# Loading the activations in two tiles, splitting the first weights inside the first norm, storing the result in quarters

### What does this kernel compute?

```python
def rmsnorm(x, g):
    xf = x.astype(jnp.float32)
    y = xf * lax.rsqrt(jnp.mean(xf * xf, axis=-1, keepdims=True) + EPS)
    return (y * g.astype(jnp.float32)).astype(x.dtype)

def swiglu_half_step(h, g, w1, w3, w2):
    u = rmsnorm(h, g)
    return h + FFN_HALF * ((jax.nn.silu(u @ w1) * (u @ w3)) @ w2)
```

### What was edited?

The load of x becomes two transfers of one token tile each, counted on two semaphores, and the norm's squares wait for their own tile. The wait for constants and vector table moves from the head of each engine's program to the first place that reads them. In the first stage ScalarE makes `w_hi` of slot 0 between the two turned quarters that it moves, and of slots 1 and 2 behind the second; VectorE makes `w_lo` of slots 0 and 1 ahead of `u_lo`, and of slot 2 behind it. TensorE runs 12 filler products of zeros (128 x 512, bfloat16) ahead of the first transposes, 4 more between the transposes of the two tiles, and 4 behind the last transposes. Each quarter of `h` is stored as soon as it is updated.

```diff
-        def lead_scalar(act, stage):
-            for slot, ring_stage in LEAD.get(stage, ()):
+        def lead_scalar(act, stage, some=slice(0, None)):
+            for slot, ring_stage in LEAD.get(stage, [])[some]:
                 make_hi(act, slot, ring_stage, 0)
...
         def norm_scalar(act, s):
             m, split = norm_no[s], s in SPLIT_STAGES
             act.preload_act_table_set(LOG_AND_EXP)
-            act.wait_ge(S("in_loaded"), 32)
             for q in range(4):
                 tt = q // 2
-                act.wait_ge(S("h_loaded"), 16)
+                act.wait_ge(S(("h_loaded", "h_moved")[tt]), 16)
...
+            act.wait_ge(S("in_loaded"), 32)
             to = u_t if s in PLAIN_STAGES else u_hi
             turned_at = TURNED_OF.get(s, TURNED)
             for q in (1, 3):
...
                 ins.then_inc(S("u_turned"), 1)
+                if s == stages[0]:
+                    lead_scalar(act, s, slice(0, 1) if q == 1 else slice(1, None))
...
             else:
+                if s == stages[0]:
+                    dve.wait_ge(S("in_loaded"), 32)
                 turned(0, u_hi)
                 rows(1)
                 turned(2, u_hi)
                 dve.drain()
+                if s == stages[0]:
+                    lead_vector(dve, s, slice(0, 2))
                 for q in (0, 2, 1, 3):
                     lo(q)
...
         def norm_tensor(pe, s):
-            calm = s in (stages[0], "attn")
-            if not calm:
+            calm = s == "attn"
+            if s == stages[0]:
+                pe.wait_ge(S("pool_setup"), 1)
+                keep_busy(pe, 12)
+                pe.wait_ge(S("in_loaded"), 32)
+            elif not calm:
                 keep_busy(pe, 8)
             for q in range(4):
                 if q == 2 and not calm:
...
                 mm.then_inc(S("norm_turned"), 1)
+            if s == stages[0]:
+                keep_busy(pe, 4)
...
-            sp.dma_start(h[:, :, :], io["x"].rearrange("(a p) d -> p a d", p=P)).then_inc(S("h_loaded"), 16)
+            rows_in = io["x"].rearrange("(a p) d -> p a d", p=P)
+            sp.dma_start(h[:, 0, :], rows_in[:, 0, :]).then_inc(S("h_loaded"), 16)
+            sp.dma_start(h[:, 1, :], rows_in[:, 1, :]).then_inc(S("h_moved"), 16)
...
-            sp.wait_ge(S("h_updated"), 4 * len(sums) + 1)
-            sp.dma_start(io["out"].rearrange("(a p) d -> p a d", p=P), h[:, :, :]).then_inc(S("out_stored"), 16)
-            sp.wait_ge(S("out_stored"), 16)
+            rows_out = io["out"].rearrange("(a p) d -> p a d", p=P)
+            for q in range(4):
+                sp.wait_ge(S("h_updated"), 4 * len(sums) - 2 + q)
+                sp.dma_start(rows_out[:, q // 2, (q % 2) * 512:(q % 2 + 1) * 512], half_of(h, q)).then_inc(S("h_moved"), 16)
+            sp.wait_ge(S("h_moved"), 16 + 4 * 16)
```

More of the change, by code:

```diff
@@ L2708, in _ @@
                     norm_scalar(act, s)
-                    if s == stages[0]:
-                        lead_scalar(act, s)
                 if s.startswith("ffn"):
@@ L2719, in _ @@
             dve.memset(stat[:, 15:16], LN_EPS).then_inc(S("stat_ready"), 1)
-            dve.wait_ge(S("in_loaded"), 32)
             for s in stages:
@@ L2725, in _ @@
                     norm_vector(dve, s)
-                    lead_vector(dve, s, slice(0 if s == stages[0] else 2, None))
+                    lead_vector(dve, s, slice(2, None))
                 if s.startswith("ffn"):
@@ L2733, in _ @@
         def _(pe):
-            pe.wait_ge(S("in_loaded"), 32)
             for s in stages:
```

### What did one profiled run look like?

How to read it: one execution, slowest core, us unless ns; L and a number is a source line. 1 busy time by engine, 2 the same in 40 slices (tenths; PEclk the granted TensorE clock), 3 DMA queues, 4 the chain that set the end, 5 groups by cost and what they waited for, 6 DMA issues and landing times.

```text
span 2298.7 us, 42440 instructions
## 1 busy us (share of the span) xinstructions
PE 2186.0 (95%) x15408; PEld 1958.2 (85%) x15408; DVE 1484.1 (65%) x2798; ACT 1025.4 (45%) x1737; POOL 21.6 (1%) x32
## 2 busy tenths in 40 slices
PE   7999999899999998999998879989999999999998
PEld 6998997799889976899887647878888999999997
DVE  4556997555645546655584555998887666666665
ACT  4434765433533346533451344326734444444443
POOL 0000000000000000000000000000000000000000
PEclk9999999999999998999999999999999999999999
DMA  5554654355475544455431014443477666666563
GB/s 197 179 185 157 213 187 129 129 189 178 154 275 191 183 121 131 153 190 184 153 111 31 11 45 138 140 136 134 154 236 237 206 222 202 208 185 189 183 188 132
DMA packets 107230, 377.28 MB, mean 164 GB/s; under 512 B 11696, under 2 KB 17600, under 8 KB 106752
## 3 DMA queue, kind: packets, MB, share of 16 engines
q1 hardware_dynamic: 102528, 354.88, 47.1%
q0 software_dynamic: 4608, 21.15, 3.0%
HBM read 362.29 MB, written 13.69 MB: 164 GB/s over the span
## 4 chain that ended last, share of the span: by engine, by line
PE 83%; DVE 8%; ACT 3%; DVEq 2%; DMA 2%; issue 1%; ACTq 1%; SPq 0%
PE bank L341 68%; PE bank L367 4%; PE bank L1512 3%; PE bank L2398 3%; DMA ring<-in_w 1%; DVE arena L2541 1%; DVE arena L2534 1%; ACTq L464 1%; PE bank L554 1%; DVE arena L2535 1%; ACT w_hi L293 1%; PE bank L323 1%; PE bank L325 0%; DVE arena L2562 0%; DVE arena L2559 0%
## 5 line engine op out<-in xcount | busy, mean ns | idle before, releaser
L298 DVE TENSOR_TENSOR w_lo<-ring,w_hi 128x1024 fp32r<-128x1024 f32 x581 | 702.2, 1223 | 426.2 <-ACT w_hi L293 424.3
L293 ACT ACTIVATE w_hi<-ring 128x1024 fp32r<-128x1024 f32 x581 | 605.7, 1057 | 636.0 <-PE bank L341 561.0
L341 PE MATMUL bank<-u_hi,w_hi 128*128 128x256 f32 x2568 | 730.3, 284 | 8.0 <-DVE w_lo L298 8.0
L341 PE MATMUL bank<-u_hi,w_lo 128*128 128x256 f32 x2568 | 728.1, 284 | 0.0
L341 PE MATMUL bank<-u_lo,w_hi 128*128 128x256 f32 x2568 | 728.1, 284 | 0.0
L341 PEld LDWEIGHTS bank<-u_hi,w_hi 128*128 128x128 f32 x2568 | 493.6, 192 | 19.5 <-DVE w_lo L298 8.9
L341 PEld LDWEIGHTS bank<-u_lo,w_hi 128*128 128x128 f32 x2568 | 493.7, 192 | 7.4 <-issue 0.5
L341 PEld LDWEIGHTS bank<-u_hi,w_lo 128*128 128x128 f32 x2568 | 493.7, 192 | 0.0
L341 PE MATMUL bank<-w_hi,x_hi 128*128 128x512 f32 x992 | 391.8, 395 | 8.3 <-DVE x_lo L1018 4.0
L341 PE MATMUL bank<-w_lo,x_hi 128*128 128x512 f32 x992 | 390.3, 393 | 0.0
L341 PE MATMUL bank<-w_hi,x_lo 128*128 128x512 f32 x992 | 387.7, 391 | 0.0
(11 more groups left out here) (310 smaller groups left out, 1776.9 us busy)
## 6 DMA issues: line engine op xcount, KB each, us to landing
ring<-in_w SPq DMA_DIRECT2D x264, 512.0 KB, 3.6
ring<-in_expert_u SPq DMA_DIRECT2D x128, 512.0 KB, 3.5
ring<-in_expert_v SPq DMA_DIRECT2D x128, 512.0 KB, 4.2
ring<-in_ssm_in SPq DMA_DIRECT2D x40, 512.0 KB, 4.3
gate_dram<-con SPq DMA_DIRECT2D x16, 576.0 KB, 2.8
arena<-gate_dram POOLq DMA_DIRECT2D x9, 1024.0 KB, 8.7
ring<-in_ssm_out SPq DMA_DIRECT2D x16, 512.0 KB, 3.6
ring<-in_w_o SPq DMA_DIRECT2D x16, 512.0 KB, 4.4
```

The source lines that it names most:

```text
L293: act.activation(w_hi[slot][:, :], ring[slot][:, :], ACT.Copy).then_inc(hi_made[slot], 1)
L298: dve.tensor_tensor(w_lo[slot][:, :], ring[slot][:, :], w_hi[slot][:, :].bitcast(F32), ALU.subtract).then_inc(freed[slot], 1)
L341: mm = pe.matmul(out, left[a], right[b], start=start and n == 0, stop=stop and n == 2, skip_group_check=True)
```

### How long did it take before?

| | before |
|---|---|
| median of 3 runs | 2301.22 us |
| profiled execution, its time | 2300.47 us |
| profiled execution, its span | 2298.7 us |
| TensorE busy / share | 2186.0 us / 95% |
| VectorE busy / share | 1484.1 us / 65% |
| ScalarE busy / share | 1025.4 us / 45% |
| mean granted TensorE clock | 0.982 |
| HBM traffic | 164 GB/s over the span |

### What was expected?

The prediction took start-up and the tail behind the last matmul, not TensorE, as the bound where the change acts. It summed 2301.2 - 5.7 - 1.9 + 0.6 = 2294.2 us, 8 times in 10 between 2291.0 and 2297.5.

### What happened to the run time?

New time over old: 0.9957, so close to no change.

The changed kernel takes 2288.35 us (median of 6 runs, 2285.66 to 2291.66), against 2299.65 us for the kernel before in the same comparison (6 runs, 2297.21 to 2303.43). The ratio is 0.9957, 95% interval 0.9943 to 0.9972: the medians are 11.3 us apart, the ratio stands for 9.9 us, and its interval for 6.4 to 13.1 us. Run again unchanged it gave 0.9953 (0.9939 to 0.9966).

A forecast was written before the change was run, and what follows sets the result against it.

The forecast's parts named there:

- Faster by over 0.2%: Whole kernel: the changed kernel beats the one before by more than 0.2%, chance 0.85.
- the two main mechanisms: Start-up before the steady stream, 5.7 us saved, and the tail behind the last matmul, 1.9 us saved.
- the base: Time of the kernel before, from which the forecast sum starts: 2301.2 us.
- The first tile lands near 4.7 us and the norm moves forward by 2.1 us: Start: a 512 KB half of x lands about 1.1 us sooner; squares to transposes run about 2.1 us earlier.
- The constants come before the scaled rows: Start, first transposes: the constants they still need come at 6.8 us, before the rows at about 7.2.
- The steady stream begins near 22.9, 5.7 us earlier: Start: with u_hi products under u_lo, the stream begins near 22.9 us instead of 28.55, 5.7 us saved.
- 0.6 us are given back for imperfect filling: Start: 0.6 us added to the sum; products cost up to 1 us if fillers do not raise the clock.
- The quarters save 1.9 us: End: three quarters of the store move under the updates; the last lands near 2296.4 us, 1.9 us saved.
- The rival: a lower granted clock later, 2307 us: After the start: longer unbroken TensorE activity lowers the clock from 0.982 to 0.976, costing about 13 us; slower had chance 0.03.

### Why the prediction missed its range, and what the gain is

The main cause of the measured outcome is the shorter start-up: the steady stream of products (those behind the first weight tile, which then hardly pause) begins at 21.76 us instead of 28.55, 6.8 us earlier, and no later stage takes it back. With only the old order put back into the changed kernel, all weight splits behind the whole norm again, the stream began at 26.18, 4.4 us later, and the kernel took 2292.95 us instead of 2288.75. With ScalarE's first square made to wait for constants and vector table again it began at 25.92, 4.2 us later (0.5 us of which are that the square came at 7.31, later even than the 6.81 of the kernel before). Beside the 28.55 of the kernel before, either of these two kernels is only 2.4 or 2.6 us early: order and early square together give more than the sum of each alone. In both, TensorE stood still for about 5 us and was then granted half its clock (0.50): with the old order its first products ran 0.21 us apart, with the late square the transposes and four fillers ran slowly. That this accounts for the whole of the interplay is not shown. The part of the gain that lies behind the last product is the store in quarters, 1.7 us.

The forecast was 2294.2 us in a range of 2291.0 to 2297.5; 2288.35 us came. Faster by over 0.2% was right, and the two main mechanisms, the start and the tail, are those of the trace. Of the miss of 5.9 us, 1.6 are the base, 1.1 and 0.6 two terms of the start, 0.2 the tail the other way, and 2.8 are not accounted for by any term. Step by step:

- *The first tile lands near 4.7 us and the norm moves forward by 2.1 us.* The first square was at 4.59, 2.2 us earlier. Right.
- *The constants come before the scaled rows.* Not quite, and without cost: the vector table, issued at 2.14, took 5.0 us to land, near 7.1, after the rows had begun (6.96). The first transposes began at 7.59, 0.63 us after the rows, as in the kernel before (9.27 and 9.90).
- *The steady stream begins near 22.9, 5.7 us earlier.* This is the term that was mis-sized: 6.8 us measured. The forecast carried over the durations of the kernel before, above all 1.94 and 1.97 us for two groups of 8 transposes. They took 1.07 and 1.09 us. The second turned quarter was therefore ready for ScalarE at 11.0, not near 12.1, the second w_lo ended at 14.4 instead of 15.5, `u_lo` at 18.5 instead of 19.8, and the whole chain stood 1.1 us earlier. The old rows were themselves rows of a slow engine: 16 transposes behind a TensorE that had done nothing since the start. With all fillers taken out of the changed kernel the transposes took 1.94 and 1.69 us and 0.6 of the 1.1 us were lost again; the rest is the second group, shorter than 1.97 us even so, and a first square 0.1 us earlier than forecast. The size also varies from execution to execution: with the same code at its start and one store at its end, the kernel began its stream at 22.92, on the forecast, but by luck: its clock had fallen ahead of the first transposes (1.90 us), and four slow fillers kept back the second.
- *0.6 us are given back for imperfect filling.* Nothing was: the u_hi products ran 0.12 us apart in the changed kernel, against 0.21 at first in the kernel before. Fillers were not needed for that: without any the products were 0.12 us apart as well, behind a pause of 1.57 us, against 5.44 us in the kernel before. With all 20 fillers taken out the stream began at 22.36, 0.6 us late; but in one of the three executions with the whole changed start it began at 22.92, as the clock had fallen after the first fillers and four slow ones took 1.91 us in the way of the transposes. Whether they pay on the average is open.
- *The quarters save 1.9 us.* 1.7 us: the tail went from 6.95 to 5.23 us, and with one store back in the changed kernel it was 6.95 again. The mechanism was right: the last quarter landed 2.2 us after its issue where the whole took 4.0.
- *The base is 2301.2 us.* The median of six is 2299.65, so 1.6 us of the miss are the base.
- *The rival: a lower granted clock later, 2307 us.* It did not occur; the mean granted clock was 0.984 against 0.982.

So 2299.65 - 6.8 - 1.7 = 2291.2 us is what the two traces account for, within the range. The remaining 2.8 us have the size of the scatter that the forecast did not allow for: between its first steady product and its first update of `h` the kernel before took 2263.20 us in one execution and 2256.70 in another, and its medians in four sets of 6 to 21 executions lay between 2296.12 and 2299.65 us. By the means of all 53 and 11 executions the gain is 9.7 us, 1.2 more than start and tail. So the forecast's range of 6.5 us left little for its terms beside base and scatter. That part is argued from the size of the scatter, not shown; what those 2.8 us are stays open.

The Trainium skill, page "TensorE: Matmul & The Clock Gate", section "What's actually happening", says that a TensorE that has been idle is given half of its 2.4 GHz. The traces agree: with the old order the granted clock was 0.50 behind a pause of 5.0 us, and the products went from 0.12 to 0.21 us apart.

The page "DMA: Bandwidth & Descriptors" of the Trainium skill, section "Anatomy of one DMA — SWDGE (gpsimd) path", fits a transfer of that path by a fixed 2.0 us plus its bytes at 436 GB/s. As an estimate that gives 4.4 us for the whole result and 2.6 us for a quarter; the traces have 4.0 us from issue to landing for the whole and 2.2 for a quarter, both on SyncE's queue, so each is 0.4 us less and the difference of 1.8 us is the same. As an estimate from these two figures alone, 0.6 us of the quarter's 2.2 go with its size and 1.6 do not: what cannot be hidden behind the last update is mostly that fixed part.

### What carries over to other kernels?

At a start, look for what stands in series only by program order. A later pass that needs a slow operand (here `u_lo`) should not keep back an earlier pass that doesn't; moving 2.4 us of weight splits ahead of 4.2 us of work was worth 4.4 us, where the overlap alone had been put at 2.5 us, since it also shortened the pause behind which TensorE ran at half pace. Take durations for a forecast from rows in which the engine runs at the pace that it will have after the change. And when the forecast gain is below one per cent, set its range from the scatter between executions and check it by marks in the trace: with both kernels run twice, the start repeated within 0.6 us and the tail within 0.1, where the stretch between them moved by 6.5. One more execution with the changed start began its stream 1.2 us later, so marks are best taken from more than one execution too.

### What did the runs show of the hardware that was not expected?

The granted-clock column can be wrong in the first microseconds. From 19.9 to 22.9 us the kernel before ran its products 0.21 us apart in both profiles; the first reports the full clock there, the second half of it. Windows of the one and then of the other:

```profile
19.50:23.00 3.50, 3.42 (x16) 3.45 (x17) 2.25 (x2) 0.00 (x0) 0.00 (x0) 1.00 0.70 202
```

```profile
19.50:23.00 3.50, 3.29 (x15) 3.32 (x16) 2.38 (x3) 0.00 (x0) 0.00 (x0) 0.50 0.71 200
```

The page "TensorE: Matmul & The Clock Gate" of the Trainium skill, section "Seeing it yourself", warns that such clock records have been seen to be unreliable; these two windows agree. The changed kernel without fillers also had a granted clock of 1.00 from 7.5 to 9.5 us, where 8 transposes took 1.94 us. The duration of one matmul of known shape is the safer sign: 8 transposes took 1.07 us or 1.94, and 4 fillers of 128 x 512 took 1.03 us or 1.91.

Fillers are no lever that holds in every execution. The same 12 took 5.01 us in one run, 4.33 in a second and 4.22 in a third; the transposes that followed them ran fast in the first two, after 1.3 and 1.7 us, and slow in the third, after 2.1 us.
